# Second layer's output projection in three rounded passes, split in the stage before it

## The chip, the cores and the metric

The kernel runs on one core of one Trainium2 chip. The metric is device time in microseconds (us) for one execution, from inputs in HBM to the output in HBM.

The engines that matter here: TensorE (PE, with its weight loads as PEld), VectorE (DVE), ScalarE (ACT), GpSimd (POOL), and SyncE (SP), which issues most of the transfers (DMA).

## What is computed

A trunk of two pre-norm residual layers over 512 tokens of width 1024, in float32. The first layer mixes with RWKV-7 heads and sparse attention, the second with stick-breaking attention; each is followed by a mixture of experts (top 1 of 4 groups, then top 2 of 8 experts in it). The part that matters is the second layer's mixer and the step behind it:

```python
z = einsum('bqhd,bshd->bhqs', q, k) * HEAD_DIM ** -0.5     # 16 heads of 64, blocks of 128 queries
log_keep = where(before, log_sigmoid(-z), 0.0)             # before: key position < query position
log_tail = cumsum(log_keep, axis=3, reverse=True) - log_keep
weight = where(before, exp(log_sigmoid(z) + log_tail), 0.0)
y_c = einsum('bhqs,bshd->bqhd', weight, v)
x = x + y_c @ od_w_out[o]                                  # the output projection, 1024 x 1024
x = x + hierarchical_moe(rmsnorm(x, moe_norm[i]), ...)     # router, then the experts
```

## The kernel before

The program is a row of stages, each with one instruction list per engine, and a barrier of all engines between stages. Tokens are cut into `TT` = 4 tiles of 128. In the second layer the stages are: the q/k/v projection (`odd_project`), the stick stage (`stick_breaking`), the router stage (`router`, which begins with the output projection), the experts (`experts`), the final norm.

**The stick stage** passes 32 units, a query tile t (from 3 down to 0) with a pair of heads f. For a unit of tile t, L = (t+1) x 128 keys are in play. TensorE makes the scores (L1402), ScalarE the sigmoid into `keep` (L1459), GpSimd the causal edge by a select (L1478), VectorE the product from the right by two scans into `tail` (L1491, one for each head, second operand a tile of zeros), TensorE transposes `tail` (L1414, two units later), ScalarE copies it to `wT` (L1467), and TensorE multiplies with the differences of v (L1427, three units later). After each four units ScalarE copies a half tile of the result, transposed, to `yT` (L1448). Every engine's list is in order of units. SyncE loads `od_w_out` at the start of the stage into two ring units (below).

**The output projection** (L360, in `out_project`) multiplies, for each of four token tiles and two halves h of 512 columns, eight 128x128 blocks of `yT` with 128x512 blocks of the weights, in fp32. VectorE adds each result to x (L447), TensorE transposes the new x (L370), ScalarE makes its square sum (L422) and the normalised row (L431), TensorE the router logits (L380), VectorE chooses the experts, and GpSimd scatters the rows to `sorted_rows` by expert (L561, two transfers for a tile). Tile i + 1's projection runs while tile i is routed. `xn`, the row to scatter, has two buffers, so the square of tile i waits for the scatter of tile i - 2. At the end SyncE waits for all scatters and reads the first experts' rows (L1038).

**The ring** (`ExpertWeights`) holds 11 units of 2 MB, into which SyncE loads the experts' weights in order, three units for an expert. Units 8 and 9 (`GUEST`) hold the two halves of the output weights first. In the router SyncE issues units 0 to 7 at once (L614), unit 8 when the eighth half product is done, unit 9 after the first rows.

**Three passes** exist already in the projections (L1266): a float is cut by a bit mask (`HIGH_BITS`) into a high part that the rounded format fp32r holds, and the rest, and a product is high x high + high x low + low x high in three fp32r matmuls.

## Time and profile before

| | us |
|---|---|
| runs, median of 3 (lowest to highest) | 1790.07 (1783.17 to 1791.1) |
| the profiled execution | 1790.9 |
| its span | 1789.2 |
| stick stage, 1141.7 to 1216.8 | 75.1 |
| router, up to the last output product, 1216.8 to 1281.4 | 64.6 |
| router, from there to the first expert product, 1281.4 to 1302.1 | 20.7 |
| second layer's experts, 1302.1 to 1773.4 | 471.3 |

Times in the trace count from the start of the span. The rows below are of four kinds: windows give the busy time of each engine in a stretch; groups give all instructions of one line and shape with their busy time and mean; timelines give instructions in order of time with the idle time before them and what ended it; the view of a line gives shortest, median and longest duration, or the time of its transfers from issue to landing. A busy matmul record overlaps the next, so the distance between starts is what a matmul costs in a stream.

### The profile page before, as it was taken

The numbers are of one execution on the slowest core, as the hardware profiler recorded it, in microseconds if no ns is written. First come the engines' busy times: TensorE is split into PE (matmuls) and PEld (weight loads), VectorE is DVE, ScalarE is ACT, GpSimd is POOL, SyncE is SP. The second block draws the span as 40 slices with busy tenths as digits, with TensorE's granted clock in tenths as the row PEclk, the third lists the DMA queues.
The fourth block names the chain that finished last, engine by engine and source line by source line (L and its number), as shares of the span: only waits on it lengthen the run. The fifth ranks groups of instructions, "written<-read, shape, count | busy, mean of one in ns | idle before, by whom it ended". The sixth has DMA issues, their size and how long they took to land. (4 is left out here: it accounts for less than half of the span.)

```text
span 1789.2 us, 27525 instructions
## 1 busy us (share of the span) xinstructions
PE 1640.0 (92%) x11012; PEld 867.7 (48%) x11141; DVE 1131.2 (63%) x1888; ACT 468.6 (26%) x779; POOL 164.3 (9%) x190
## 2 busy tenths in 40 slices
PE   6999977779989999999997999999989999999995
PEld 4756666655533333333332887664533333333332
DVE  5557967773437777677777534362447677776676
ACT  5253333454301111111112421362211111111112
POOL 2000723420100000000000022110100000000000
PEclk9999999999989999999998899999999999999997
DMA  5541000025779999999995251207689999999992
GB/s 155 152 123 54 7 3 3 4 96 198 277 304 424 428 425 426 427 425 426 426 423 209 88 172 47 95 2 280 241 349 425 427 425 427 426 426 427 426 423 106
DMA packets 100177, 475.37 MB, mean 266 GB/s; under 512 B 26833, under 2 KB 65745, under 8 KB 74448
## 3 DMA queue, kind: packets, MB, share of 16 engines
q1 hardware_dynamic: 96672, 460.99, 63.9%
q0 software_dynamic: 3376, 12.58, 1.9%
q8 instruction: 90, 1.47, 0.3%
q14 instruction: 39, 0.32, 0.1%
HBM read 454.67 MB, written 18.87 MB: 265 GB/s over the span
## 5 line engine op out<-in xcount | busy, mean ns | idle before, releaser
L707 PE MATMUL ps<-w_unit,xT 128*48 128x512 f32 x1024 | 455.7, 598 | 4.8 <-DVE xT L764 4.8
L708 PE MATMUL ps<-w_unit,xT 128*48 128x512 f32 x1024 | 455.7, 598 | 0.0
L809 DVE SCALAR_TENSOR_TENSOR x<-ps,gate_by_expert,x 128x512 f32<-128x512 f32 x512 | 348.4, 744 | 139.6 <-PE ps L759 139.5
L707 PEld LDWEIGHTS ps<-w_unit,xT 128*48 128x48 f32 x1024 | 126.8, 124 | 313.3 <-issue 307.4
L737 PE MATMUL ps<-w_unit,hidT 128*48 128x512 f32 x1024 | 249.3, 607 | 12.1 <-issue 12.1
L832 ACT ACTIVATE y_high_low<-y_cut 48x512 fp32r<-48x512 f32 x128 | 80.4, 628 | 403.9 <-DVE y_cut L780 401.5
L759 PE MATMUL ps<-y_high_low,slots_to_tokens 128*128 128x512 f32 x512 | 160.2, 435 | 13.8 <-DVE y_high_low L784 13.1
L759 PEld LDWEIGHTS ps<-y_high_low,slots_to_tokens 128*128 128x128 f32 x512 | 89.1, 195 | 133.1 <-issue 67.9
L1268 PE MATMUL ps<-hT_high,w_high 128*128 128x512 f32 (+1 forms) x336 | 136.7, 407 | 7.8 <-PE ps L1270 3.8
L1270 PE MATMUL ps<-hT_high,w_low 128*128 128x512 f32 (+1 forms) x336 | 133.3, 397 | 0.0
L1269 PE MATMUL ps<-hT_low,w_high 128*128 128x512 f32 (+1 forms) x336 | 132.9, 395 | 0.0
L708 PEld LDWEIGHTS ps<-w_unit,xT 128*48 128x48 f32 x1024 | 126.8, 124 | 0.0
L737 PEld LDWEIGHTS ps<-w_unit,hidT 128*48 128x48 f32 x1024 | 60.2, 123 | 120.9 <-issue 120.9
L360 PE MATMUL ps<-w_unit,yT 128*128 128x512 f32 x256 | 113.8, 596 | 1.7 <-PEq L78 1.7
L825 ACT ACTIVATE gate_act_hid<-ps 48x512 f32<-48x512 f32 x64 | 37.9, 592 | 294.3 <-PE ps L708 294.3
L772 DVE TENSOR_TENSOR gate_act_hid<-gate_act_hid,ps 48x512 f32<-48x512 f32 x64 | 44.3, 692 | 107.2 <-ACT gate_act_hid L825 90.2
L780 DVE TENSOR_SCALAR y_cut<-ps 48x512 int32<-48x512 int32 x128 | 87.6, 684 | 5.6 <-PE ps L737 3.6
L784 DVE TENSOR_TENSOR y_high_low<-ps,y_cut 48x512 fp32r<-48x512 f32 x128 | 88.2, 689 | 4.0
L1268 PEld LDWEIGHTS ps<-hT_high,w_high 128*128 128x128 f32 (+1 forms) x336 | 63.5, 189 | 36.4 <-issue 21.4
L360 PEld LDWEIGHTS ps<-w_unit,yT 128*128 128x128 f32 x256 | 47.3, 190 | 54.6 <-issue 54.6
L1270 PEld LDWEIGHTS ps<-hT_high,w_low 128*128 128x128 f32 (+1 forms) x336 | 63.5, 189 | 15.2
L1269 PEld LDWEIGHTS ps<-hT_low,w_high 128*128 128x128 f32 (+1 forms) x336 | 63.7, 190 | 14.3 <-issue 0.2
(374 smaller groups left out, 2066.3 us busy)
## 6 DMA issues: line engine op xcount, KB each, us to landing
w_unit<-in_moe_w SPq DMA_DIRECT2D x184, 2048.0 KB, 26.9
w_unit<-in_moe_w SPq DMA_DIRECT2D x16, 1024.0 KB, 31.9
x_rows<-sorted_rows SPq DMA_DIRECT2D x64, 192.0 KB, 26.4
w_unit<-in_od_w_qkv SPq DMA_DIRECT2D x12, 1024.0 KB, 5.6
w_raw<-in_ev_w_in SPq DMA_DIRECT2D x10, 1024.0 KB, 7.0
sorted_rows<-bias SPq DMA_DIRECT2D x32, 192.0 KB, 5.7
w_unit<-in_ev_w_out SPq DMA_DIRECT2D x2, 2048.0 KB, 11.7
w_unit<-in_od_w_out SPq DMA_DIRECT2D x2, 2048.0 KB, 10.5
```

Of the source, the lines that this page charges most:

```text
L360: last = nc.tensor.matmul(ps_out[2 * (i % 2) + h][:, :], yT[:, f, tok(i)], w[h][:, f, :], start=f == 0, stop=f == KD - 1)
L707: nc.tensor.matmul(ps_1[0:MB, :], xT[b][:, k, :], w1[:, k, :], start=k == 0, stop=k == KD - 1)
L708: last = nc.tensor.matmul(ps_3[UP:UP + MB, :], xT[b][:, k, :], w3[:, k, :], start=k == 0, stop=k == KD - 1)
L737: last = nc.tensor.matmul(ps_y[h][half[h], :], hidT[:, k, :], w2[:, k, h * FF:(h + 1) * FF], start=k == 0, stop=k == KF - 1)
L759: nc.tensor.matmul(ps_c[t % 2 * 2 + h][:, :], sel_of(n)[:, t * P:(t + 1) * P], y[:, h, :], start=True, stop=True).then_inc(spread_out, 1)
L780: nc.vector.tensor_scalar(cut[half[h], :].bitcast(I32), ps_y[h][half[h], :].bitcast(I32), HIGH_BITS, None, ALU.bitwise_and).then_inc(maske ...
L784: nc.vector.tensor_tensor(y[half[1 - h], h, :], ps_y[h][half[h], :], cut[half[h], :], ALU.subtract).then_inc(low_out, 1)
L809: nc.vector.scalar_tensor_tensor(out=xs, in0=ps_c[i % 4][:, :], scalar=gate(t), in1=xs, op0=ALU.mult, op1=ALU.add).then_inc(added, 1)
L832: nc.scalar.activation(y[half[h], h, :], cut[half[h], :], ACT.Copy).then_inc(high_out, 1)
L1268: nc.tensor.matmul(out, lhsT[0], rhs[0], start=start, stop=False)
L1269: nc.tensor.matmul(out, lhsT[0], rhs[1], start=False, stop=False)
L1270: return nc.tensor.matmul(out, lhsT[1], rhs[0], start=False, stop=stop)
```

## The change

The second layer's output projection becomes three rounded passes, and what they need is made in the stick stage. Units 5, 6 and 7 of the ring are allotted before the stick stage, beside 8 and 9. In the stick stage each of 16 pieces of the weights (128x512) and six half tiles of y is masked by VectorE (high part into unit 6, 7 or 5), subtracted by GpSimd (low part in place), and rounded in place by ScalarE. The tile of zeros shrinks to one column, read repeatedly. The router takes the tiles in reverse order, so that the tile finished last is projected last; its y is split at the start of the router. SyncE loads units 0 to 4 at the start, 6 and 8 at the seventh half product, 5 and 7 at the eighth. The first layer's router (no `y_rounded`) keeps its path.

```diff
@@ class Core
+    def sb_rounded(self, name, shape, ctx, side="left"):
+        with self.nc.sbuf_tensor(f"{name}_rounded_{self.made}", shape, F32R, side=side) as rounded:
+            pass
+        return self.sb(name, shape, ctx=ctx, side=side), rounded
@@ router
-    order = list(range(TT))
+    split = y_rounded is not None
+    order = list(reversed(range(TT))) if split else list(range(TT))
...
-            wts.load(sp, range(GUEST[0]))
-            sp.wait_ge(out_done, 2 * TT)
-            wts.load(sp, GUEST[:1])
+            if split:
+                wts.load(sp, range(Y_HIGH))
+                sp.wait_ge(out_done, 2 * TT - 1)
+                wts.load(sp, (W_HIGH[0], GUEST[0]))
+                sp.wait_ge(out_done, 2 * TT)
+                wts.load(sp, (Y_HIGH, W_HIGH[1]))
+            else:
...
+                    if split and i == LAST and f == 0:
+                        pe.wait_ge(y_low_done, 1)
+                        pe.wait_ge(y_high_done, 1)
...
+                    if split:
+                        last = three_passes(nc, out, (y_high[:, f, tok(i)], y_low[:, f, tok(i)]),
+                                            (w_high[h][:, f, :], w_low[h][:, f, :]), f == 0, f == KD - 1)
+                    else:
+                        last = nc.tensor.matmul(out, yT[:, f, tok(i)], w[h][:, f, :], start=f == 0, stop=f == KD - 1)
...
@@ ExpertWeights
+Y_HIGH, W_HIGH = 5, (6, 7)
...
+    def split_guest(self):
+        return [[self.rounded[j][:, :].rearrange("p (f n) -> p f n", f=KD) for j in units] for units in (W_HIGH, GUEST)]
...
@@ stick_breaking
-    zero = c.sb("zero", [P, T], ctx=ctx)
+    zero = c.sb("zero", [P, 1], ctx=ctx)
...
+    SPLIT_HALVES, FIRST_W = 2 * (TT - 1), 5
...
+    def piece(u):
+        return u - FIRST_W if FIRST_W <= u < FIRST_W + len(raw) else None
...
@@ stick_breaking, ScalarE
+            def w_high(n):
+                act.wait_ge(w_low_done, n + 1)
+                nc.scalar.activation(high[n], cut[n], ACT.Copy).then_inc(w_high_done, 1)
...
+                    if u % 4 == 1 and 0 <= u // 4 - 2 < SPLIT_HALVES:
+                        y_high(u // 4 - 2)
+                    if piece(u - 2) is not None:
+                        w_high(piece(u - 2))
@@ stick_breaking, GpSimd
+                if i % 4 == 2 and 0 <= i // 4 - 2 < SPLIT_HALVES:
+                    half = i // 4 - 2
+                    pool.wait_ge(y_masked, half + 1)
+                    nc.gpsimd.tensor_tensor(y_part(y_rounded, half), y_part(yT, half),
+                                            y_part(wts.y_high(wts.unit), half), ALU.subtract).then_inc(y_low_done, 1)
+                if piece(i - 2) is not None:
+                    n = piece(i - 2)
+                    pool.wait_ge(w_masked, n + 1)
+                    nc.gpsimd.tensor_tensor(low[n], raw[n], cut[n], ALU.subtract).then_inc(w_low_done, 1)
@@ stick_breaking, VectorE
                     nc.vector.tensor_tensor_scan(tail[i % DEEP][:, a, 0:L][:, ::-1],
-                                                 keep[i % DEEP][:, a, 0:L][:, ::-1], zero[:, 0:L], 1.0,
+                                                 keep[i % DEEP][:, a, 0:L][:, ::-1],
+                                                 zero[:, :].to_broadcast([P, L]), 1.0,
                                                  ALU.mult, ALU.add).then_inc(scanned, 1)
+                if i % 4 == 1 and 0 <= i // 4 - 2 < SPLIT_HALVES:
+                    half = i // 4 - 2
+                    dve.wait_ge(y_out, half + 1)
+                    nc.vector.tensor_scalar(y_part(wts.y_high(wts.unit), half).bitcast(I32), y_part(yT, half).bitcast(I32),
+                                            HIGH_BITS, None, ALU.bitwise_and).then_inc(y_masked, 1)
+                if piece(i) is not None:
+                    n = piece(i)
+                    if n % KD == 0:
+                        dve.wait_ge(wts.guest_in[n // KD], 16)
+                    nc.vector.tensor_scalar(cut[n].bitcast(I32), raw[n].bitcast(I32), HIGH_BITS, None,
+                                            ALU.bitwise_and).then_inc(w_masked, 1)
```

On VectorE, units 7 to 11 of the stick stage (the last of the first query tile, 512 keys, and four of the next, 384 keys) stand so before (`x2` is one scan for each head, numbers behind names are the program's buffer numbers):

```order
L1491 SCALAR_TENSOR_TENSOR tail_456<-keep_452,zero 128x512 x2
L1491 SCALAR_TENSOR_TENSOR tail_453<-keep_449,zero 128x384 x2
L1491 SCALAR_TENSOR_TENSOR tail_454<-keep_450,zero 128x384 x2
L1491 SCALAR_TENSOR_TENSOR tail_455<-keep_451,zero 128x384 x2
L1491 SCALAR_TENSOR_TENSOR tail_456<-keep_452,zero 128x384 x2
```

Nothing stands there between the scans of two units; and after, on VectorE, where `w_unit_453` is ring unit 8 with the raw weights, `w_unit_451` unit 6 and `w_unit_450` unit 5:

```order
L1577 SCALAR_TENSOR_TENSOR tail_462<-keep_458,zero 128x512 x2
L1590 TENSOR_SCALAR w_unit_451<-w_unit_453 128x512
L1577 SCALAR_TENSOR_TENSOR tail_459<-keep_455,zero 128x384 x2
L1590 TENSOR_SCALAR w_unit_451<-w_unit_453 128x512
L1577 SCALAR_TENSOR_TENSOR tail_460<-keep_456,zero 128x384 x2
L1584 TENSOR_SCALAR w_unit_450<-yT 128x4x128
L1590 TENSOR_SCALAR w_unit_451<-w_unit_453 128x512
L1577 SCALAR_TENSOR_TENSOR tail_461<-keep_457,zero 128x384 x2
L1590 TENSOR_SCALAR w_unit_451<-w_unit_453 128x512
L1577 SCALAR_TENSOR_TENSOR tail_462<-keep_458,zero 128x384 x2
L1590 TENSOR_SCALAR w_unit_451<-w_unit_453 128x512
```

A mask of a weight piece has moved in behind each unit's scans, and a mask of a half tile of y behind those of unit 9.

On GpSimd the same five units before (the selects of the causal edge):

```order
L1478 AFFINE_SELECT keep_452<-keep_452 128x2x128
L1478 AFFINE_SELECT keep_449<-keep_449 128x2x128
L1478 AFFINE_SELECT keep_450<-keep_450 128x2x128
L1478 AFFINE_SELECT keep_451<-keep_451 128x2x128
L1478 AFFINE_SELECT keep_452<-keep_452 128x2x128
```

One select stands there for each unit; and after, on GpSimd:

```order
L1555 AFFINE_SELECT keep_458<-keep_458 128x2x128
L1565 TENSOR_TENSOR w_unit_rounded<-w_unit_453,w_unit_451 128x512
L1555 AFFINE_SELECT keep_455<-keep_455 128x2x128
L1565 TENSOR_TENSOR w_unit_rounded<-w_unit_453,w_unit_451 128x512
L1555 AFFINE_SELECT keep_456<-keep_456 128x2x128
L1565 TENSOR_TENSOR w_unit_rounded<-w_unit_453,w_unit_451 128x512
L1555 AFFINE_SELECT keep_457<-keep_457 128x2x128
L1560 TENSOR_TENSOR yT_rounded<-yT,w_unit_450 128x4x128
L1565 TENSOR_TENSOR w_unit_rounded<-w_unit_453,w_unit_451 128x512
L1555 AFFINE_SELECT keep_458<-keep_458 128x2x128
L1565 TENSOR_TENSOR w_unit_rounded<-w_unit_453,w_unit_451 128x512
```

Behind each select stands now a subtraction, at unit 10 two, ahead of the next unit's select.

On SyncE, the second layer's router before (`w_unit` with the ring's numbers 0 to 9):

```order
L614 DMA w_unit4_475<-in_moe_w3 128x4096
L614 DMA w_unit5_476<-in_moe_w2 128x4096
L614 DMA w_unit6_477<-in_moe_w1 128x4096
L614 DMA w_unit7_478<-in_moe_w3 128x4096
L614 DMA w_unit8_447<-in_moe_w2 128x4096 [waits unit_in6_22]
L1038 DMA x_rows0_485<-sorted_rows 128x384 [waits rooted_93,eps_added_92]
L1038 DMA x_rows1_486<-sorted_rows 128x384
L1038 DMA x_rows2_487<-sorted_rows 128x384
L614 DMA w_unit9_448<-in_moe_w1 128x4096
```

Only unit 8 waits there for products; and after, on SyncE:

```order
L657 DMA w_unit4_487<-in_moe_w3 128x4096
L657 DMA w_unit6_451<-in_moe_w1 128x4096 [waits unit_in6_22]
L657 DMA w_unit8_453<-in_moe_w2 128x4096
L657 DMA w_unit5_450<-in_moe_w2 128x4096 [waits unit_in6_22]
L657 DMA w_unit7_452<-in_moe_w3 128x4096
L1088 DMA x_rows0_494<-sorted_rows 128x384 [waits rooted_93,eps_added_92]
L1088 DMA x_rows1_495<-sorted_rows 128x384
L1088 DMA x_rows2_496<-sorted_rows 128x384
L657 DMA w_unit9_454<-in_moe_w1 128x4096
```

Units 5, 6 and 7 have moved from the first stream of loads, which waits for nothing, behind the waits for the seventh and eighth half product, together with unit 8.

## Rows read from the trace of the kernel before

**Rows 1.** Windows: stretch, length, engines' busy time (instructions), granted clock, DMA share, GB/s.

```profile
1141.70:1216.80 75.10, 73.86 (x704) 48.79 (x704) 49.88 (x65) 49.16 (x73) 15.17 (x32) 1.00 0.16 57
1216.80:1281.40 64.60, 64.22 (x210) 33.52 (x210) 18.21 (x76) 13.63 (x16) 5.32 (x12) 1.00 0.75 295
...
1350.00:1400.00 50.00, 50.00 (x227) 18.67 (x231) 38.25 (x60) 7.80 (x14) 0.00 (x0) 1.00 1.01 425
```

**Rows 2.** Groups by shape, VectorE's scans: busy, mean ns | idle before, releaser.

```profile
L1491 DVE TENSOR_TENSOR_SCAN tail<-keep,zero 128x512 f32<-128x512 f32 x16 | 18.8, 1227 | 6.3 <-POOL keep L1478 6.3
L1491 DVE TENSOR_TENSOR_SCAN tail<-keep,zero 128x384 f32<-128x384 f32 x16 | 14.5, 945 | 6.0 <-POOL keep L1478 6.0
L1491 DVE TENSOR_TENSOR_SCAN tail<-keep,zero 128x256 f32<-128x256 f32 x16 | 10.2, 679 | 5.1 <-POOL keep L1478 5.1
L1491 DVE TENSOR_TENSOR_SCAN tail<-keep,zero 128x128 f32<-128x128 f32 x16 | 5.9, 412 | 4.1 <-POOL keep L1478 4.1
```

**Rows 3.** Timeline: start, us, engine, line; one unit's scans and its transposes.

```profile
1196.43 1.27 DVE L1491 TENSOR_TENSOR_SCAN tail<-keep,zero 128x256 f32<-128x256 f32 x2 [0.53 <-POOL keep L1478]
...
1198.72 0.66 PE L1414 MATMUL ps<-ident,tail 128*128 128x128 f32 x4
```

**Rows 4.** Timeline of TensorE: fp32 product in the router, three passes in the projection.

```profile
1216.87 20.84 PE L360 MATMUL ps<-w_unit,yT 128*128 128x512 f32 x48 [0.77 <-PEq L78]
1237.55 1.05 PE L370 MATMUL ps<-ident,x 128*128 128x128 f32 x8
...
1108.03 0.40 PE L1268 MATMUL ps<-hT_high,w_high 128*128 128x512 f32 x1
...
1116.14 0.39 PE L1270 MATMUL ps<-hT_high,w_low 128*128 128x512 f32 x1
```

**Rows 5.** Groups by shape, whole span: masks, subtractions and rounding copies of 128x512.

```profile
L1171 DVE TENSOR_SCALAR hT_scratch<-hT_scratch 128x512 int32<-128x512 int32 x8 | 3.4, 422 | 2.9 <-ACT hT_scratch L1154 2.9
...
L2270 POOL TENSOR_TENSOR A_eye<-A,eye 128x512 f32<-128x512 f32 x20 | 25.3, 1269 | 42.3 <-ACT A L2448 42.2
...
L1158 ACT ACTIVATE hT_high<-hT_scratch 128x512 fp32r<-128x512 f32 x8 | 5.1, 638 | 0.0
```

**Rows 6.** Timeline of GpSimd at the stick stage's start; view of the scans' line.

```profile
1144.13 0.41 POOL L1478 TENSOR_SCALAR_AFFINE_SELECT keep<-keep 128x256 f32<-128x256 f32 x1 [58.22 <-ACT keep L1459]
1145.03 1.04 POOL L1478 TENSOR_SCALAR_AFFINE_SELECT keep<-keep 128x256 f32<-128x256 f32 x1 [0.49 <-ACT keep L1459]
...
L1491 DVE TENSOR_TENSOR_SCAN tail<-keep,zero x64: 397/812/1358, 1144.6 to 1212.8; 128x512 f32<-128x512 f32 x16, 128x384 f32<-128x384 f32 x16, 128x256 f32<-128x256 f32 x16, 128x128 f32<-128x128 f32 x16
```

**Rows 7.** Timelines in the first layer: VectorE alone, and GpSimd beside VectorE.

```profile
163.41 1.23 DVE L1240 TENSOR_SCALAR w_cut<-w_raw 128x2048 int32<-128x2048 int32 x1 [0.25 <-DVE W L1922]
164.67 2.29 DVE L1245 TENSOR_TENSOR w_low<-w_raw,w_cut 128x2048 fp32r<-128x2048 f32 x1
...
191.17 2.21 DVE L1240 TENSOR_SCALAR w_cut<-w_raw 128x2048 int32<-128x2048 int32 x1
193.41 3.26 DVE L1245 TENSOR_TENSOR w_low<-w_raw,w_cut 128x2048 fp32r<-128x2048 f32 x1
...
192.25 8.21 POOL L1856 TENSOR_TENSOR kk<-kk,W 128x504 f32<-128x504 f32 x4
```

**Rows 8.** Line view, scatters of tiles two, three; timelines of GpSimd, ScalarE, SyncE.

```profile
DMA to landing us min/median/max: 3.3/3.4/3.5
...
DMA to landing us min/median/max: 8.0/8.3/8.6
...
1274.77 0.95 POOL L561 DMA_INDIRECT sorted_rows<-xn,dest  x1 [0.30 <-issue]
...
1281.49 1.06 ACT L422 ACTIVATE xn<-x 128x1024 f32<-128x1024 f32 x1 [5.91 <-DVE x L447]
...
1297.59 1.28 SPq L1038 DMA_DIRECT2D x_rows<-sorted_rows  x3
```

**Rows 9.** Windows: a stretch of the first layer, columns as in rows 1.

```profile
200.00:300.00 100.00, 78.11 (x1904) 59.97 (x1902) 74.14 (x137) 38.13 (x70) 39.19 (x33) 0.95 0.03 5
```

More of the change, by code:

```diff
@@ L351, in _ @@
         def _(pe):
-            w = wts.guest()
+            if split:
+                w_high, w_low = wts.split_guest()
+                y_high, y_low = wts.y_high(wts.rounded), y_rounded
+            else:
+                w = wts.guest()
             def out_project(i, h, fs):
@@ L357, in out_project @@
                         pe.wait_ge(wts.guest_in[h], 16)
+                    if split and i == LAST and f == 0:
+                        pe.wait_ge(y_low_done, 1)
+                        pe.wait_ge(y_high_done, 1)
                     if i >= 2 and f == 0:
                         pe.wait_ge(added, 2 * (i - 2) + h + 1)
-                    last = nc.tensor.matmul(ps_out[2 * (i % 2) + h][:, :], yT[:, f, tok(i)], w[h][:, f, :],
-                                            start=f == 0, stop=f == KD - 1)
+                    out = ps_out[2 * (i % 2) + h][:, :]
+                    if split:
+                        last = three_passes(nc, out, (y_high[:, f, tok(i)], y_low[:, f, tok(i)]),
+                                            (w_high[h][:, f, :], w_low[h][:, f, :]), f == 0, f == KD - 1)
+                    else:
+                        last = nc.tensor.matmul(out, yT[:, f, tok(i)], w[h][:, f, :], start=f == 0, stop=f == KD - 1)
                     if f == KD - 1:
@@ L416, in _ @@
         def _(act):
+            if split:
+                act.wait_ge(y_low_done, 1)
+                nc.scalar.activation(wts.y_high(wts.rounded)[:, :, tok(LAST)], wts.y_high(wts.unit)[:, :, tok(LAST)],
+                                     ACT.Copy).then_inc(y_high_done, 1)
             for i in range(TT):
@@ L492, in destine @@
                 V.tensor_copy(dest[:, t, :], row[:, t, :]).then_inc(dest_done, 1)
+            if split:
+                V.tensor_scalar(wts.y_high(wts.unit)[:, :, tok(LAST)].bitcast(I32), yT[:, :, tok(LAST)].bitcast(I32), HIGH_BITS,
+                                None, ALU.bitwise_and).then_inc(y_masked, 1)
             link(V.memset(g8[:, :, :], NEG))
@@ L548, in _ @@
             made = chain(pool, slots_made)
+            if split:
+                pool.wait_ge(y_masked, 1)
+                nc.gpsimd.tensor_tensor(y_rounded[:, :, tok(LAST)], yT[:, :, tok(LAST)],
+                                        wts.y_high(wts.unit)[:, :, tok(LAST)], ALU.subtract).then_inc(y_low_done, 1)
             for ap, step in ((r.slot_row[:, :], CAP), (r.slot0[:, :], 0)):
@@ L596, in start_layer, with add_split_units @@
     def start_layer(self, w1, w3, w2):
-        self.dram, self.unit = (w1, w3, w2), {}
+        self.dram, self.unit, self.rounded = (w1, w3, w2), {}, {}
+    def add_split_units(self, ctx, units):
+        for j in units:
+            self.unit[j], self.rounded[j] = self.c.sb_rounded(f"w_unit{j}", [P, UNIT], ctx, side="right")
     def add_units(self, ctx, units):
@@ L1048, in moe @@
         xn = c.sb("xn", [P, 2, D], ctx=ctx)
-        router(nc, c, ctx, ps, x, xn, yT, gain, w_group, w_expert, xrows, r, wts)
+        router(nc, c, ctx, ps, x, xn, yT, gain, w_group, w_expert, xrows, r, wts, y_rounded)
     wts.add_units(slots, range(GUEST[-1] + 1, UNITS))
@@ L1371, in stick_breaking @@
 @stage
[L1372 removed]
+def stick_breaking(nc, c, ctx, ps, qT, kT, dv, dv_last, yT, y_rounded, w_out, wts):
     PAIRS = C_HEADS // 2
@@ L1386, in stick_breaking, with y_part @@
     ps_z, ps_t, ps_y = [two(0), two(2)], two(4), [ps[6], ps[7]]
+    w_masked, w_low_done, w_high_done, y_masked, y_low_done, y_high_done = (
+        c.sem(n) for n in ("w_masked", "w_low_done", "w_high_done", "y_masked", "y_low_done", "y_high_done"))
+    raw, low, cut, high = ([tiles[j][:, f * BANK:(f + 1) * BANK] for j in units for f in range(KD)]
+                           for tiles, units in ((wts.unit, GUEST), (wts.rounded, GUEST), (wts.unit, W_HIGH),
+                                                (wts.rounded, W_HIGH)))
+    SPLIT_HALVES, FIRST_W = 2 * (TT - 1), 5
+    def y_part(tile, half):
+        t, f = units[4 * half]
+        return tile[:, f:f + 4, t * P:(t + 1) * P]
+    def piece(u):
+        return u - FIRST_W if FIRST_W <= u < FIRST_W + len(raw) else None
     with nc.Block() as block:
@@ L1450, in empty, with y_high @@
                                      ACT.Copy).then_inc(y_out, 1)
+            def w_high(n):
+                act.wait_ge(w_low_done, n + 1)
+                nc.scalar.activation(high[n], cut[n], ACT.Copy).then_inc(w_high_done, 1)
+            def y_high(half):
+                act.wait_ge(y_low_done, half + 1)
+                nc.scalar.activation(y_part(wts.y_high(wts.rounded), half), y_part(wts.y_high(wts.unit), half),
+                                     ACT.Copy).then_inc(y_high_done, 1)
             for i in range(N + LAG_T):
@@ L2729, in even_mixer @@
     wts.add_units(slots, range(GUEST[0]))
-    return yT, ctx
+    return yT, None, ctx
 @stage
```

21 lines of the change are left out of this document (13 added, 8 removed).

## The prediction

> **What bounds the kernel now.** I read the stage windows first. The stick stage takes 75.1 us with TensorE busy for 73.9, and the stretch in which the second layer's router stage multiplies by the output weights takes 64.6 us with TensorE busy for 64.2 [rows 1]. So both are TensorE's: there a shorter matmul stream is worth its whole length, and a late operand costs its whole lateness. The experts behind them are TensorE's as well (50.00 of 50.00 us busy while the transfers run at 425 GB/s [rows 1]), so whatever the two stages give or lose moves everything after them and nothing in the experts gives it back. The question is then twofold: how much TensorE's stream in the router shrinks, and whether the work that buys this fits under TensorE's stream in the stick stage.
>
> VectorE looks free there (49.9 of 75.1 us). The rows by tile length say how free: for each of the four query tiles eight units (pairs of heads) pass, and VectorE waits for GpSimd's select for 6.3, 6.0, 5.1 and 4.1 us per eight units, that is 0.79, 0.75, 0.64 and 0.51 us in each unit [rows 2]. That wait, and not the rest of the stage, is the room for new work. The one unit shown in order of time has a second margin: its scans end at 1196.43 + 1.27 = 1197.70, and its transposes start at 1198.72 [rows 3], so VectorE can be 1.0 us late at this tile before TensorE waits.
>
> **The change part by part.** *The out-projection.* Now the first 48 records of the fp32 product start at 1216.87 and the transposes behind them at 1237.55, 20.68 / 48 = 0.431 us a record, and each of the 64 products of this layer has two: 0.862 us. Three rounded passes of the same shape, 128x128 by 128x512, run in the projection stage: 36 of them start from 1108.03 to 1116.14, 0.232 us apart, 0.695 us for three [rows 4]. Their three weight loads are hidden there, and the operands here have the same form. Gain 64 x 0.167 = **10.7 us**, all on TensorE's path.
>
> *The split in the stick stage.* It adds 16 pieces of the weights and 6 half tiles of y, 128x512 each; the seventh part of y (the last tile) is split at the start of the router, 40 us before TensorE wants it. Each of the 22 is a mask on VectorE, a subtraction on GpSimd and a rounding copy on ScalarE. By the nearest rows: mask 0.42 us, subtraction 1.27, copy 0.64 [rows 5]. Masks of weights follow units 5 to 20, their subtractions the selects of units 7 to 22; masks and subtractions of y come at units 9, 10, then 13, 14, and so on to 29, 30.
>
> What hides GpSimd's 1.27 us? At first sight everything: GpSimd is busy for 15.2 us of the stage. But the trace shows the two engines getting in each other's way. In this very stage a select takes 0.41 us when VectorE waits, and 1.04 when it starts in the middle of a scan; the longest scan is 1.358 us where the mean of that length is 1.227 [rows 2, 6]. In the first layer, where GpSimd ran tensor-by-tensor products back to back (8.21 us for four), the mask of 128x2048 took 2.21 us instead of 1.23, and the subtraction behind it 3.26 instead of 2.29 [rows 7]: 1.0 us late each, most of one GpSimd product. So a subtraction on GpSimd costs VectorE between about 0.15 us (what a select cost a scan, 1.358 against 1.2) and its whole 1.27. I take 1.0, since the operation is the one of rows 7, and 0.16 for a select, since a late VectorE no longer waits for it.
>
> By units, then, with 0.42 + 1.0 + 0.16 = 1.58 us added by a weight piece and 1.42 by a half tile of y:
> - Units 5 and 6: 0.58 in a wait of 0.79, nothing. Unit 7: 1.58 - 0.79 = 0.8 us late.
> - Units 8 to 15: 8 x 1.58 + 2 x 1.42 - 6.0 = 9.5 us.
> - Units 16 to 22: 5 masks, 7 subtractions, 7 selects, 2 of y: 2.1 + 7.0 + 1.1 + 2.8 - 7 x 0.64 = 8.5 us.
> - Less the 1.0 us of margin: 17.8. The last tile's two parts of y each overrun their neighbours' waits by some 0.4: + 0.8.
>
> Stick stage **+18.6 us**. With the whole 1.27 and 0.41 instead of 1.0 and 0.16 it is 16 x 0.52 + 4 x 0.27 + 0.5 = 9.9 more, +28.5; with 0.16 for a subtraction VectorE is about 1 us late, and ScalarE, which has 49.2 us of work in the stage [rows 1] and gets 22 x 0.64 = 14.1 more, has room on the whole but not in the units that hold two copies; I allow 2 us for both. These are my ends: +2 and +28.5.
>
> *The ring.* Units 5, 6 and 7 are no longer loaded at the start; 6 and 8 are issued when the seventh half product is done, 5 and 7 at the eighth. At 425 GB/s [rows 1] a unit of 2048 KB takes 4.9 us, four 19.7 us. Before, only unit 8 was issued there, and the transfers had room until the sorted rows were read at 1297.59 [rows 8]. What collides with them are the scatters of the tokens. The third and fourth tile's normalisation waits until the scatter of the tile two before has landed. Before, the second tile's scatter went out at 1274.77, landed 3.3 us later with nothing beside it, and ScalarE wanted it at 1281.49: 6.7 us. Now TensorE's eight products in between are 1.3 us shorter, so 5.4 us, and the first two units start together with it; scatters beside unit transfers landed after 8.0 to 8.6 us [rows 8]. Some 3 us late, on the path, because the last tile's logits queue behind that activation. The last scatter and the rows behind it on the same queue: bytes for four units and three scatters fill most of the 25 us left, about 1 us late (0 to 5). Together **+4 us**, with 0 and 8 as ends. By the time the rows arrive the ring is as full as before.
>
> The zero tile of one column, the reversed order of tiles and the pool's new size I cost at nothing: the scans read as many elements, and the tiles are alike; if the scan of a repeated zero were slower, VectorE's lateness would grow one for one.
>
> **Sum** against the profiled execution's own 1790.9 us (0.8 above the median): 1790.9 + 18.6 - 10.7 + 4 = 1802.8, say **1803 us**.
>
> **The rivals.**
> 1. *The engines get along* (not slower): a scan whose second input is one repeated column, or short gaps between scans, let GpSimd through, and the subtraction costs VectorE no more than a select did. Then ScalarE's +2 decides: 1790.9 + 2 - 10.7 + 4 = 1786. It decides as soon as a subtraction costs under 0.3 us. For it speaks that select and scan cost each other only 0.16 us on VectorE's side; against it rows 7.
> 2. *A subtraction holds VectorE for its whole length*, and a select too: the upper end, 1790.9 + 28.5 - 10.7 + 4 = 1813. It comes about if the two engines never work at once when both want to. For it speaks that a select waits for a scan's end (1.04 against 0.41 us [rows 6]); against it that VectorE lost 1.0 and not 1.27 in rows 7. The Trainium skill has this as a rule, in "SBUF — State Buffer", section "SBUF: two separate sides": the pair of ports that VectorE and GpSimd share is an exclusive lock, held for the whole instruction, also against a VectorE operation with two SBUF inputs. Rows 6 and 7 agree in kind, the 1.0 us is a little less than its letter, and by its letter the time is this rival's.
> 3. *The router gives its gain back*: the scatters and the last rows are late by some 9.5 us under the four units. 1790.9 + 18.6 - 10.7 + 9.5 = 1808. Against it: the bytes fit.
> 4. *The clock falls* in the stick stage, as TensorE is busy for only some 70% of it. Units 8 to 22 would need twice 2.56 and 1.9 us of TensorE, 41 + 27 = 68 us where VectorE's pace gives 30 + 22 = 52: about 1819. Against it: a stretch of the first layer with TensorE 78% busy had 0.95 of the clock [rows 9].
> 5. *The change doesn't do what it says*: the three passes go no faster than the fp32 product, because their weight loads aren't hidden: 1813. Against it the same form in rows 4.
>
> **How the numbers follow.** The forecast has 0.52, the rivals 0.17, 0.15, 0.09, 0.05 and 0.02. The forecast's own spread, from a delay of 0.8 to 1.1 us and the ring's 0 to 8, is about 1796 to 1810. Leaving out the lower half of rival 1 (some 0.09) and the far ends of rivals 2 and 4 (some 0.09) gives 1787 to 1817. A measurement of this kernel can tell about 0.5% (9 us) from no change. Above 1799 lie 0.85 of the forecast and nearly all of rivals 2 to 5: 0.73. Below 1781 lies only a rival 1 without any lateness in the router: 0.06. The rest, 0.21, is between.
>
> **What would show it.** In the changed trace: the stick stage at 90 to 100 us instead of 75, TensorE's transposes waiting for VectorE's scans from the second tile on, scans stretched by about 1 us, and GpSimd subtractions of 1.3 to 2.5 us between them; three passes 0.232 us apart in the router and the out-projection's stretch some 10 us shorter; the fourth tile's square waiting for a scatter. If the stick stage stays under 78 us, the contention was not there and rival 1 holds; if TensorE's clock is low in it, rival 4.

## The result, and the profile after

| | us |
|---|---|
| before, median of 5 runs | 1785.23 (1783.17 to 1791.1) |
| after, median of 5 runs | 1805.14 (1802.3 to 1806.77) |
| after / before | 1.0111, 95% interval 1.0096 to 1.0126 |
| profiled execution of after, its span | 1804.5, 1802.8 |

The changed kernel is slower by 1.1%, some 20 us. The forecast was 1803 us, with a range of 1787 to 1817 and a chance of 0.73 for slower. The profiled execution of before (1790.9) was a long one: the same work ahead of the stick stage took 6.6 us more in it than in that of after (first scan at 1144.65 against 1138.03). So the stages are compared by their own lengths. Four stretches cover everything from the first scan on: to the first product with the output weights, from there to the start of the last addition of a half product, from there to the first expert's operand (`xT`), and to the end of the span.

| stretch, us | before | after | difference | forecast |
|---|---|---|---|---|
| first scan to first product | 72.2 | 92.8 | +20.5 | +18.6 |
| first product to last addition | 63.9 | 53.3 | -10.6 | -10.7 |
| last addition to first operand | 20.8 | 31.7 | +10.9 | +4 |
| experts and end | 487.6 | 487.0 | -0.6 | 0 |

**The stick stage.** Windows of the changed kernel: the four query tiles of the stick stage (from the first scan of one to the first scan of the next), then the out-projection, the 20 us behind its last half products, and a stretch of the experts; columns as in [rows 1].

```profile
1138.00:1162.30 24.30, 24.24 (x242) 16.46 (x239) 20.93 (x20) 14.73 (x16) 7.66 (x10) 1.00 0.42 158
1162.30:1192.20 29.90, 24.13 (x195) 15.59 (x193) 29.90 (x27) 19.52 (x29) 24.65 (x20) 0.89 0.00 1
1192.20:1214.10 21.90, 17.71 (x131) 11.18 (x132) 20.24 (x24) 13.87 (x26) 16.71 (x16) 0.77 0.01 1
1214.10:1230.80 16.70, 13.54 (x121) 8.77 (x121) 8.80 (x19) 9.53 (x23) 5.98 (x9) 0.90 0.00 1
1230.75:1285.00 54.25, 53.80 (x275) 45.30 (x276) 19.03 (x78) 14.84 (x17) 7.68 (x13) 1.00 0.73 277
1275.60:1296.00 20.40, 11.05 (x69) 9.31 (x67) 7.05 (x30) 2.94 (x3) 3.81 (x4) 0.79 0.95 388
1345.00:1395.00 50.00, 50.00 (x226) 19.57 (x232) 36.66 (x58) 7.46 (x14) 0.00 (x0) 1.00 1.01 425
```

Before, the four tiles took 23.1, 20.3, 15.2 and 13.5 us. In the second one VectorE has taken TensorE's place as the engine that sets the pace: it is busy for 29.90 of 29.90 us, TensorE for 24.13. The same engine's groups by shape (busy, mean ns | idle before, releaser), to be held against [rows 2]:

```profile
L1577 DVE TENSOR_TENSOR_SCAN tail<-keep,zero 128x384 f32<-128x384 f32 x16 | 23.9, 1533 | 0.0
L1577 DVE TENSOR_TENSOR_SCAN tail<-keep,zero 128x512 f32<-128x512 f32 x16 | 19.9, 1293 | 6.2 <-POOL keep L1555 6.2
L1577 DVE TENSOR_TENSOR_SCAN tail<-keep,zero 128x256 f32<-128x256 f32 x16 | 17.1, 1107 | 1.5 <-POOL keep L1555 1.5
L1590 DVE TENSOR_SCALAR w_unit<-w_unit 128x512 int32<-128x512 int32 x16 | 11.3, 709 | 0.0
L1577 DVE TENSOR_TENSOR_SCAN tail<-keep,zero 128x128 f32<-128x128 f32 x16 | 8.1, 558 | 2.9 <-POOL keep L1555 2.9
```

The wait of 6.0 us ahead of the scans of 384 is gone, and the scans themselves, which do the same work as before, went from 945 to 1533 ns. How, the timelines of VectorE and then of GpSimd show (start, us):

```profile
1166.59 2.00 DVE L1577 TENSOR_TENSOR_SCAN tail<-keep,zero 128x384 f32<-128x384 f32 x2
1168.51 0.40 DVE L1584 TENSOR_SCALAR w_unit<-yT 128x512 int32<-128x512 int32 x1
1168.83 0.41 DVE L1590 TENSOR_SCALAR w_unit<-w_unit 128x512 int32<-128x512 int32 x1
1169.16 3.90 DVE L1577 TENSOR_TENSOR_SCAN tail<-keep,zero 128x384 f32<-128x384 f32 x2
...
1168.99 1.39 POOL L1560 TENSOR_TENSOR yT_rounded<-yT,w_unit 128x512 fp32r<-128x512 f32 x1 [2.06 <-DVE w_unit L1584]
1170.33 1.92 POOL L1565 TENSOR_TENSOR w_unit_rounded<-w_unit,w_unit 128x512 fp32r<-128x512 f32 x1
```

A pair of scans with only a select beside it takes 2.00 us, the pair that meets two subtractions 3.90: 0.95 us for each.

**The router.** TensorE's timeline: the first two passes, the last pass of the first 24 products and the transposes behind them.

```profile
1230.79 0.47 PE L1318 MATMUL ps<-w_unit_rounded 128*128 128x512 f32 x1 [0.80 <-PEq L84]
1231.09 0.39 PE L1319 MATMUL ps<-w_unit_rounded 128*128 128x512 f32 x1
...
1246.98 0.40 PE L1320 MATMUL ps<-w_unit_rounded,yT_rounded 128*128 128x512 f32 x1
1247.22 1.05 PE L396 MATMUL ps<-ident,x 128*128 128x128 f32 x8
```

24 products take 1247.22 - 1230.79 = 16.4 us where they took 20.7 [rows 4]: 0.685 us each instead of 0.862. Then the last tile (timelines of VectorE, ScalarE, GpSimd and of SyncE's queue, and the line view of the second tile's second scatter):

```profile
1284.09 0.69 DVE L477 TENSOR_TENSOR x<-ps,x 128x512 f32<-128x512 f32 x1 [0.74 <-PE ps L1320]
1297.85 0.16 DVE L485 RECIPROCAL rstd<-ss 128x1 f32<-128x1 f32 x1 [11.58 <-ACT ss L458]
...
1296.00 1.06 ACT L452 ACTIVATE xn<-x 128x1024 f32<-128x1024 f32 x1 [15.98 <-DMA sorted_rows<-xn,dest]
...
1279.20 0.95 POOL L598 DMA_INDIRECT sorted_rows<-xn,dest  x1 [0.30 <-issue]
1306.00 1.38 POOL L598 DMA_INDIRECT sorted_rows<-xn,dest  x1 [17.42 <-DVE dest L522]
...
1275.65 9.43 SPq L657 DMA_DIRECT2D w_unit<-in_moe_w  x4
1311.28 1.28 SPq L1088 DMA_DIRECT2D x_rows<-sorted_rows  x3
...
DMA to landing us min/median/max: 16.7/16.7/16.7
```

The loads of four units start at 1275.65 (two, and two more from 1284.08 on). The scatter of 1279.20 lands 16.7 us later (3.3 to 3.5 before [rows 8]), and the last tile's square, whose input was complete at 1284.8, starts at 1296.00. VectorE waits 11.58 us for what follows from it.

### The profile page after: what moved, and what is told of

The parts are those of the page before. It is cut to its first block and busy times, and to the rows that moved or that the text cites. A ratio compares the mean times of both kernels' runs of the same rounds, so it can differ in the third digit from the quotient of the medians.

```text
span 1802.8 us, 27722 instructions
## 1 busy us (share of the span) xinstructions
PE 1638.1 (91%) x11076; PEld 885.5 (49%) x11205; DVE 1162.3 (64%) x1911; ACT 481.1 (27%) x802; POOL 206.2 (11%) x213
## 5 line engine op out<-in xcount | busy, mean ns | idle before, releaser
L1318 PEld LDWEIGHTS ps<-hT_high,w_high 128*128 128x128 f32 (+1 forms) x336 | 63.9, 190 | 34.3 <-issue 18.9
L1577 DVE TENSOR_TENSOR_SCAN tail<-keep,zero 128x512 f32<-128x512 f32 (+3 forms) x64 | 69.0, 1123 | 10.6 <-POOL keep L1555 10.6
L1320 PEld LDWEIGHTS ps<-hT_high,w_low 128*128 128x128 f32 (+1 forms) x336 | 63.9, 190 | 15.4
## 6 DMA issues: line engine op xcount, KB each, us to landing
w_unit<-in_moe_w SPq DMA_DIRECT2D x16, 1024.0 KB, 31.7
```

The costliest lines, as they stand in the source:

```text
L1318: nc.tensor.matmul(out, lhsT[0], rhs[0], start=start, stop=False)
L1320: return nc.tensor.matmul(out, lhsT[1], rhs[0], start=False, stop=stop)
L1577: nc.vector.tensor_tensor_scan(tail[i % DEEP][:, a, 0:L][:, ::-1], keep[i % DEEP][:, a, 0:L][:, ::-1], zero[:, :].to_broadcast([P, L]), 1. ...
```

## The experiments

Two theories were to be tested. *Contention*: in the stick stage GpSimd's subtractions hold VectorE up; against it stand VectorE's added work, ScalarE's copies, and the clock. *Loads*: the late units hold up the scatter; against it stands the shorter out-projection, which takes room away from the scatter. The stretches of all runs are in one table at the end of this section; "change" is the changed kernel.

### Without the subtractions

```diff
-                act.wait_ge(w_low_done, n + 1)
+                act.wait_ge(w_masked, n + 1)
...
-                if piece(i - 2) is not None:
-                    n = piece(i - 2)
-                    pool.wait_ge(w_masked, n + 1)
-                    nc.gpsimd.tensor_tensor(low[n], raw[n], cut[n], ALU.subtract).then_inc(w_low_done, 1)
```

The same is done for the parts of y. The low parts are left out: the three passes read the high parts in their place.

> The changed kernel without GpSimd's 22 subtractions in the stick stage: masks on VectorE and rounding copies on ScalarE stay, and the low parts of the weights and of three tiles of y are left out (the three passes read the high parts twice). Theory (GpSimd's subtraction holds VectorE up by about its own length): VectorE's added work is 22 masks of 0.40 us, 8.8 us, within the 21.5 us that it waits in the stage, so from the first scan to the router's first product it takes 73 to 76 us instead of 92.8, the granted clock is 1.0 again in the stage, and the whole is some 17 to 20 us below the changed kernel, about 1787 us. Rival A (the masks, the copies or a scan with a repeated zero cost the time themselves): 88 us or more, total 1800 or more. Rival B (the clock falls by itself as soon as units hold more work): half-rate stretches stay without the subtraction, 82 to 88 us.

Measured: 1784.86 us, 1.0008 of before (0.9993 to 1.0023). VectorE's groups:

```profile
L1568 DVE TENSOR_TENSOR_SCAN tail<-keep,zero 128x512 f32<-128x512 f32 x16 | 18.8, 1227 | 6.2 <-POOL keep L1555 6.2
L1568 DVE TENSOR_TENSOR_SCAN tail<-keep,zero 128x384 f32<-128x384 f32 x16 | 14.4, 944 | 2.8 <-POOL keep L1555 2.8
L1568 DVE TENSOR_TENSOR_SCAN tail<-keep,zero 128x256 f32<-128x256 f32 x16 | 10.2, 677 | 2.3 <-POOL keep L1555 2.3
L1581 DVE TENSOR_SCALAR w_unit<-w_unit 128x512 int32<-128x512 int32 x16 | 6.7, 418 | 0.0
L1568 DVE TENSOR_TENSOR_SCAN tail<-keep,zero 128x128 f32<-128x128 f32 x16 | 5.9, 410 | 3.6 <-POOL keep L1555 3.6
```

The stage takes 72.4 us (72.2 before), at the full granted clock. Masks, copies and the repeated zero cost 0.2 us together. And the account of the change closes: with the subtractions the scans are busy for 23.9 + 19.9 + 17.1 + 8.1 = 69.0 us instead of 49.3, the 16 masks for 11.3 instead of 6.7, together 24.3 us or 1.1 for each of the 22; VectorE's waits shrink from 14.9 to 10.6; 24.3 - 4.3 = 20.0 us, and the stage is 20.4 us longer.

### The subtractions on VectorE

```diff
                     nc.vector.tensor_scalar(cut[n].bitcast(I32), raw[n].bitcast(I32), HIGH_BITS, None,
                                             ALU.bitwise_and).then_inc(w_masked, 1)
+                    dve.wait_ge(w_masked, n + 1)
+                    nc.vector.tensor_tensor(low[n], raw[n], cut[n], ALU.subtract).then_inc(w_low_done, 1)
```

The parts of y are treated alike, and the subtractions leave GpSimd's program.

> The changed kernel with the 22 subtractions issued by VectorE, each right behind its mask; all that is computed stays. Theory (two engines hold each other up): VectorE's own work grows by 22 x (0.4 + 0.65) us, 23 us, against 21.5 us of waits that lie partly in other units; worked out per eight units as in the forecast it is 8 to 12 us late, so first scan to first product 80 to 85 us (92.8 in the changed kernel), masks all 0.40 us and scans of 384 at 0.95, total about 1795 us. Rival A (VectorE's load, not the contention, sets the stage): as slow as the changed kernel or slower, 92 us or more, 1805 or more.

Measured: 1797.44 us, 1.0080 (1.0058 to 1.0101); stage 82.6 us. Two of VectorE's groups:

```profile
L1568 DVE TENSOR_TENSOR_SCAN tail<-keep,zero 128x384 f32<-128x384 f32 x16 | 15.0, 978 | 0.0
L1587 DVE TENSOR_TENSOR w_unit_rounded<-w_unit,w_unit 128x512 fp32r<-128x512 f32 x16 | 11.7, 733 | 0.5
```

The scans of 384 are back at 978 ns, a subtraction takes 733. Work that VectorE does itself, 22 x 0.73 = 16 us, makes the stage 10.2 us longer than without subtractions; the same work on GpSimd, which has room for it, makes it 20.4 us longer. Rival A falls.

### One input instead of two on GpSimd

```diff
-                    nc.gpsimd.tensor_tensor(low[n], raw[n], cut[n], ALU.subtract).then_inc(w_low_done, 1)
+                    nc.gpsimd.tensor_scalar(low[n], raw[n], 1.0, None, ALU.mult).then_inc(w_low_done, 1)
```

> The changed kernel with GpSimd's 22 operations at the same places and of the same size, but with one input instead of two: a multiplication of the raw values by 1, so that the low parts are left out. Theory that GpSimd shuts VectorE out for as long as it runs, whatever it does: a 128x512 operation still costs VectorE about its own length, 85 to 93 us from first scan to first product, total 1797 to 1805. Rival (it is the second input that costs; one stream leaves room): 73 to 78 us, total under 1790.

Measured: 1793.87 us, 1.0049 (1.0031 to 1.0066); stage 82.7 us, between the two. GpSimd's group, then a pair of VectorE's scans and GpSimd's operations beside it:

```profile
L1564 POOL TENSOR_SCALAR w_unit_rounded<-w_unit 128x512 fp32r<-128x512 f32 x16 | 26.4, 1651 | 0.0
...
1166.29 2.20 DVE L1576 TENSOR_TENSOR_SCAN tail<-keep,zero 128x384 f32<-128x384 f32 x2
...
1166.07 1.65 POOL L1560 TENSOR_SCALAR yT_rounded<-yT 128x512 fp32r<-128x512 f32 x1
1167.69 2.10 POOL L1564 TENSOR_SCALAR w_unit_rounded<-w_unit 128x512 fp32r<-128x512 f32 x1
```

The operations are as long as the subtractions (1651 against 1663 ns), but a pair of scans beside them takes 2.20 us and not 3.90 (undisturbed 2 x 0.944 = 1.89, by the run without subtractions). On the path it is (82.7 - 72.4) / 22 = 0.47 us for one, half of the subtraction's 0.93. The means of all scans of 384 say the same: 944 ns undisturbed, 1141 beside the operation with one input, 1533 beside the subtraction. Both the theory and the rival missed: what GpSimd takes from VectorE does not go with the length of its operation. That it goes with the number of inputs fits, but is not shown by itself, as the two operations also differ in kind.

### The loads: before with late units, and after with the scatter first

The kernel before, with nothing changed but the second layer's loads:

```diff
+            if second:
+                wts.load(sp, range(5))
+                sp.wait_ge(out_done, 2 * TT - 1)
+                wts.load(sp, (6, GUEST[0]))
+                sp.wait_ge(out_done, 2 * TT)
+                wts.load(sp, (5, 7))
```

> The kernel before with the changed order of loads alone in the second layer (units 5 to 7 not loaded at the start, 6 and 8 issued at the seventh half product, 5 and 7 at the eighth); no split, no three passes, tiles in the old order. Theory (the loads alone, not the shorter out-projection, hold up the scatter): from the last addition to the first expert's operand some 29 to 32 us instead of 20.8, total 8 to 11 us above the kernel before, 1793 to 1797. Rival (the wait comes from the 10.6 us shorter products, which take away the room that the scatter had): under 4 us above the kernel before, 1789 or less.

Measured: 1795.93 us, 1.0074 (1.0057 to 1.0091), 12 us above the 1783.98 of its comparison. Last addition to first operand: 31.4 us. The last tile's square and the rows (timelines of ScalarE and of SyncE's queue):

```profile
1283.98 1.06 ACT L430 ACTIVATE xn<-x 128x1024 f32<-128x1024 f32 x1 [16.14 <-DMA sorted_rows<-xn,dest]
...
1300.52 1.28 SPq L1046 DMA_DIRECT2D x_rows<-sorted_rows  x3
```

The wait of 16 us is the same as in the changed kernel. The loads alone make the whole loss of this stretch; the shorter products have no part in it.

The changed kernel, with the units issued when the second tile's scatter has landed:

```diff
+                sp.wait_ge(scattered[1], 32)
                 sp.wait_ge(out_done, 2 * TT - 1)
                 wts.load(sp, (W_HIGH[0], GUEST[0]))
```

> The changed kernel with one wait more on the queue of the loads: the four late units are issued only when the second tile's scatter has landed. Theory (in the changed kernel that scatter lies 16 us beside the loads of four units, and the last tile's square on ScalarE waits for it, 11 us too long): the scatter lands 3.5 us after its issue, the fourth tile's square starts when the tile is added up (1 us after it instead of 12), and from the last addition to the first expert's operand it takes 20 to 25 us instead of 31.7; total 7 to 11 us below the changed kernel, 1794 to 1798. Rival (the delay only moves: the last scatter and the sorted rows then wait behind the loads): 29 us or more, total within 3 us of the changed kernel.

Measured: 1805.22 us, as the changed kernel. Timelines of ScalarE, GpSimd and SyncE's queue:

```profile
1285.02 1.06 ACT L453 ACTIVATE xn<-x 128x1024 f32<-128x1024 f32 x1 [4.80 <-DVE x L478]
...
1297.52 0.95 POOL L599 DMA_INDIRECT sorted_rows<-xn,dest  x1 [0.30 <-issue]
...
1283.98 2.06 SPq L658 DMA_DIRECT2D w_unit<-in_moe_w  x4
1313.94 1.28 SPq L1089 DMA_DIRECT2D x_rows<-sorted_rows  x3
```

The wait that looked like the culprit is gone: the square starts at 1285.02, and the last scatter is issued 10 us earlier than in the change. The rows are still read at 1313.94, 16.4 us behind that scatter, because now it is the last scatter that lies beside the loads. The rival was right: the delay only moved.

### The loads behind the rows, and in between

```diff
-                sp.wait_ge(out_done, 2 * TT - 1)
-                wts.load(sp, (W_HIGH[0], GUEST[0]))
-                sp.wait_ge(out_done, 2 * TT)
-                wts.load(sp, (Y_HIGH, W_HIGH[1]))
...
             for n in range(SLOTS):
                 r.load_rows(sp, xrows, n, n * CAP)
+            if split:
+                wts.load(sp, range(Y_HIGH, GUEST[1]))
```

> The changed kernel with the four late units issued behind the first three reads of the sorted rows instead of at the seventh and eighth half product. Theory (the four units are in the way of every scatter and of the rows: 8 MB and the scatters' bytes have to pass before the first expert can start): with them out of the way the fourth tile's square no longer waits, the rows are read some 12 us earlier, and from the last addition to the first expert's operand it takes 19 to 22 us as in the kernel before instead of 31.7; unit 5 still lands some 10 us before it is needed, so the experts do not wait; total 10 to 12 us below the changed kernel, 1793 to 1795. Rival (the ring is now emptier and the experts, whose transfers run at 425 GB/s, wait for their units): the same 20 us up to the first operand, but longer experts, 1800 or more.

Measured: 1808.57 us, 1.0134 (1.0109 to 1.0158). The operand is there after 23.2 us, 8.5 earlier, but from it to the end it takes 498.9 us instead of 487.0, of which TensorE waits 10.5 us, in ten places, for units. The rival was right again.

So the four units were split: two when the second tile's scatter has landed, two behind the rows.

```diff
-                sp.wait_ge(out_done, 2 * TT - 1)
-                wts.load(sp, (W_HIGH[0], GUEST[0]))
                 sp.wait_ge(out_done, 2 * TT)
-                wts.load(sp, (Y_HIGH, W_HIGH[1]))
+                sp.wait_ge(scattered[1], 32)
+                wts.load(sp, range(Y_HIGH, Y_HIGH + 2))
...
                 r.load_rows(sp, xrows, n, n * CAP)
+            if split:
+                wts.load(sp, range(Y_HIGH + 2, GUEST[1]))
```

> The changed kernel with GpSimd's subtractions as they are and only the loads moved: two of the four late units when the second tile's scatter has landed, two behind the first reads of the rows. Theory: 9 to 11 us below the changed kernel, 1794 to 1797, all of it between the last addition and the first expert's operand (20 to 23 us instead of 31.7). Rival: within 3 us of the changed kernel.

Measured: 1799.67 us, 1.0079 (1.0061 to 1.0097): 5.5 us below the change, half of what was expected.

### Another split, and the best of both

ScalarE's copy rounds the raw values, VectorE subtracts the rounded ones; at most one subtraction in a unit:

```diff
-                nc.scalar.activation(high[n], cut[n], ACT.Copy).then_inc(w_high_done, 1)
+                nc.scalar.activation(high[n], raw[n], ACT.Copy).then_inc(w_high_done, 1)
...
-                    nc.vector.tensor_scalar(cut[n].bitcast(I32), raw[n].bitcast(I32), HIGH_BITS, None,
-                                            ALU.bitwise_and).then_inc(w_masked, 1)
+                    dve.wait_ge(w_high_done, n + 1)
+                    nc.vector.tensor_tensor(low[n], raw[n], high[n].bitcast(F32), ALU.subtract).then_inc(w_low_done, 1)
```

> The changed kernel with the split made in another way: ScalarE writes the rounded high part straight from the raw values (the copies that it makes anyway), VectorE subtracts it from them, one subtraction of about 0.73 us in a unit at most, and there is neither a mask nor a subtraction on GpSimd in the stick stage. Theory (added VectorE work is free up to its wait for the select in a unit, 0.79, 0.75, 0.64 and 0.51 us by tile, and only what exceeds it is paid): first scan to first product 73 to 77 us (72.2 before, 82.5 with mask and subtraction on VectorE, 92.8 with the subtraction on GpSimd); total 16 to 20 us below the changed kernel, 1785 to 1789. Rival (ScalarE's copies or the hand-over between the engines cost as much): over 80 us, 1793 or more.

Measured: 1786.01 us, 1.0005 (0.9992 to 1.0019); stage 73.3 us, 1.1 above before. VectorE's group of the weights' subtractions:

```profile
L1583 DVE TENSOR_TENSOR w_unit_rounded<-w_unit,w_unit_rounded 128x512 fp32r<-128x512 f32 x16 | 12.1, 755 | 0.0
```

VectorE's 22 subtractions, 0.75 us each, fit almost wholly into its waits.

With this split and the loads behind the rows:

> The split made by ScalarE and VectorE, and the four late units behind the rows. If the two losses are separate they add up: stick stage 73 to 77 us, products as in the changed kernel 53.3, last addition to first operand 19 to 22, total 1805 - 18 - 11 = 1776 (1773 to 1779), below the kernel before by 5 to 11 us. If one of them only hides the other, 1782 or more.

Measured: 1787.67 us, 1.0010 (1.0000 to 1.0020), nearly 12 us more than expected. TensorE's waits in the experts (us in total, times, longest), and two windows there:

```profile
PE ps L755 <- DMA w_unit<-in_moe_w: 9.5, 9, 1.5
...
1290.00:1340.00 50.00, 48.54 (x218) 18.04 (x223) 23.00 (x37) 5.87 (x11) 0.00 (x0) 0.97 1.01 427
1600.00:1700.00 100.00, 96.44 (x437) 36.91 (x451) 71.36 (x111) 15.24 (x28) 0.00 (x0) 1.00 1.01 426
```

In both windows the transfers run at 426 to 427 GB/s without a break, and over the experts TensorE waits 9.5 us for units, in nine places; in the kernel before it waits for none. The experts stand on both limits at once, and units that are late at their start are not caught up: the stretch is 8.1 us longer than before (495.8 against 487.6).

With this split and two (then three) units in between:

> The split made by ScalarE and VectorE, with two of the four late units issued when the second tile's scatter has landed and the other two behind the first reads of the rows. Theory (what the late units cost is their share of a transfer stream that is full from the rows on: four of them, 19.7 us, made the experts wait 9.5 us for weights, so the stream has some 10 us of room, two units; and in the router two units and one tile's scatter fit between the second and the last scatter): the last addition to the first operand takes 20 to 23 us, TensorE waits under 2 us for units in the experts, total 1785.5 + 1 - 10.6 + 0 to 3 = 1776 to 1779. Rival (every late unit costs its time wherever it is put): as the two versions with four early or four late ones, 1784 or more.

> As the version with two units between the scatters and two behind the rows, but three and one. Theory: three units and a scatter are some 17 us of transfers in the 12 us between the second scatter's landing and the last scatter's issue, so the last scatter and the rows are 3 to 5 us late and the experts do not wait at all; total 1779 to 1782, 2 to 5 us above the version with two. Rival (the experts gain as much as the rows lose): the same time as with two.

Measured: 1783.0 us, 0.9987 (0.9973 to 1.0000), and 1782.35 us, 0.9987 (0.9975 to 0.9998). Two and three make no difference: 25.5 + 488.6 us against 29.5 + 485.4. Both are some 2 us below the kernel before, at the edge of what the runs can tell from no change (the intervals end at 1.0000 and 0.9998), where 6 to 9 were expected of the first. In the first one the timeline of SyncE's queue and TensorE's wait are:

```profile
1266.52 0.80 SPq L658 DMA_DIRECT2D w_unit<-in_moe_w  x2
1287.09 1.28 SPq L1089 DMA_DIRECT2D x_rows<-sorted_rows  x3
...
PE ps L758 <- DMA w_unit<-in_moe_w: 2.9, 2, 1.9
```

The last scatter, issued at 1278.88, still lands 8.1 us later, behind two units and the third tile's scatter.

All runs, in us. The stretches are those of each kernel's one profiled execution. The third of the columns with stretches adds up the last addition to the first operand and the rest; in this sum the late units are paid:

| kernel | scan to product | product to addition | addition to operand + rest | median | against before |
|---|---|---|---|---|---|
| before | 72.2 | 63.9 | 20.8 + 487.6 = 508.4 | 1785.23 | |
| change | 92.8 | 53.3 | 31.7 + 487.0 = 518.7 | 1805.14 | 1.0111 |
| no subtraction | 72.4 | 53.3 | 33.9 + 487.8 = 521.7 | 1784.86 | 1.0008 |
| subtraction on VectorE | 82.6 | 53.3 | 31.7 + 487.2 = 518.9 | 1797.44 | 1.0080 |
| one input | 82.7 | 53.3 | 31.7 + 486.7 = 518.4 | 1793.87 | 1.0049 |
| before, late units | 72.2 | 63.9 | 31.4 + 487.0 = 518.4 | 1795.93 | 1.0074 |
| scatter first | 92.8 | 53.3 | 33.6 + 485.0 = 518.6 | 1805.22 | 1.0124 |
| units behind rows | 92.8 | 53.3 | 23.2 + 498.9 = 522.1 | 1808.57 | 1.0134 |
| change, two and two | 92.7 | 53.3 | 25.3 + 487.6 = 512.9 | 1799.67 | 1.0079 |
| split on ScalarE, VectorE | 73.3 | 53.3 | 32.9 + 485.0 = 517.9 | 1786.01 | 1.0005 |
| same, units behind rows | 73.3 | 53.3 | 22.4 + 495.8 = 518.1 | 1787.67 | 1.0010 |
| same, two and two | 73.3 | 53.3 | 25.5 + 488.6 = 514.1 | 1783.0 | 0.9987 |
| same, three and one | 73.3 | 53.3 | 29.5 + 485.4 = 514.9 | 1782.35 | 0.9987 |

Against the 508.4 us of before, this sum says what the late units cost: 9.5 to 14 us with all four on one side of the rows, 4.5 to 6.5 us divided.

## Why the prediction was right or wrong

**The bound, right.** Both stages were TensorE's before, and late operands in the stick stage were paid in full: the experts gave nothing back (487.0 against 487.6 us).

**The out-projection, right.** Forecast 10.7 us by 64 x 0.167; the stretch is 10.6 us shorter, with passes 0.228 us apart (16.43 / 72). Rival 5 is out.

**The split, right in kind, 1.9 us too small.** The term for units 8 to 15 was 9.5 us, and the second tile became 9.6 longer. Units 16 to 22 were to lose 8.5; the third tile lost 6.7. The first tile lost 1.1 (0.8), the last 3.1 (0.8). Up to the end of the third tile the loss is 17.4 us, where the terms gave 18.8, or 17.8 with the margin of 1.0 us taken off; so what the sum lacks lies in the last tile. Whether the margin was there, no run shows by itself. The 1.0 us for a subtraction, read in another layer [rows 7], is 0.95 in a pair of scans and 1.1 by the account that includes masks and selects. In those rows it was half of the 2.05 us that one of the four GpSimd products took beside VectorE (8.21 / 4), and not most of it, so that the size came out right is in part luck. Rival 1 fell with the stage at 92.8 us and with the run without subtractions; rival 2's +28.5 was not reached.

The Trainium skill's rule, in "SBUF — State Buffer", section "SBUF: two separate sides", gives the shared ports to one engine for a whole instruction. The trace agrees with the direction. In size, the subtraction's 0.95 us is three quarters of the 1.27 us that one takes in [rows 5]; the operation with one input, 1.65 us long, cost a scan pair 0.3 us and the stage 0.47, far from its whole length, and there the measurement decides.

**The clock, a small part of rival 4.** The granted clock was 0.89, 0.77 and 0.90 in the last three tiles, after TensorE had begun to wait for VectorE; without the subtractions it stayed at 1.00. In the second tile this cost nothing, since VectorE was busy for all of it. In the last tile TensorE's closing matmuls show it: 24 small ones took 2.22 us (1.51 before). Together with two waits for VectorE, of 0.82 and 1.44 us, this is the likely home of that tile's extra 2.3 us, which no run here separates.

**The ring, wrong in size.** The step that failed is the term of +4 us with 8 as its upper end; it measured +10.9, and rival 3, which had 0.09 because "the bytes fit", names what happened: the router gave its gain back. The mechanism that I described, the fourth tile's square behind a late scatter, is in the trace, but two steps of its working were off. First, the scatter was put at 8.0 to 8.6 us beside unit transfers [rows 8], from a place where one unit ran; here its two transfers took 11.9 and 16.7 us, until the second load had landed (1289.9) and until shortly before the third had (1297.4), and those of the third tile took 16.4 to 17.9 us, until the last load was nearly through. Second, I treated it as one late transfer. The scatter-first run shows that it is not: with that wait gone the time was the same. Nor did the bytes fit: four units of 2.1 MB and three tiles' scatters of 1.05 MB are 11.5 MB, which at 425 GB/s is an estimate of 27 us and not "most of the 25 us". Three units more have to be moved in the short stretch between products and experts, or be missed by experts that are bound by their transfers at the same time as by TensorE; "the ring is as full as before" held, and the price was that the rows came 11 us later.

**The sum.** 1802.8 came near 1804.5 because two errors met: the profiled execution of before was 5.7 us above the later median, and the ring was 7 us too cheap. That the number came so close is luck. Taken from that median, the forecast's difference of +11.9 would have given 1797, against +19.9 measured.

## What to carry to other kernels

An engine's idle time is not room as long as its work holds up the busy one: 22 subtractions on a mostly idle GpSimd made the stage 20 us longer; 22 on VectorE, with no masks (ScalarE's copy rounds) and at most one in a gap, 1 us. Where a phase stands on transfers and compute together, a buffer that is lent out ahead of it has its reload to pay for on either side of the hand-over, here 9.5 to 14 us, and half as much when divided; to see this, add up the phases on both sides of the reload and do not look at the wait that it shows up in. And forecast the difference with more care than the total: the median of before was 1790.07 with three runs and 1785.23 with five.

## What was not expected of the hardware

- A GpSimd multiplication of 128x512 with one input made the stage longer by half of what a subtraction with two inputs did (0.47 against 0.93 us), and lengthened VectorE's scans by a third (0.3 against 0.95 us for a pair), though the two are equally long beside them (1.65 and 1.66 us).
- The two transfers of a tile's scatter by GpSimd's queue landed after 3.5 us alone, and after 11.9 and 16.7 us beside loads of 2048 KB from SyncE's queue, the first of which was issued 2 to 4 us ahead of them. They ended about with the second and the third load, those of the next tile (16.4 to 17.9 us) with the last.
